# Splitting three cg products of the C mixer and joining the runs of high matmuls

## The edit

Three of the eight cg products (channels 1, 3 and 5) become split products. In channels 1 to 6 TensorE issues the highs of all split products of a channel first, and then their lows; in the even channels plain cg stands ahead of them. ScalarE and VectorE take up the three more slabs in the same order as the others, so the order in which the buffers of w_hi and w_lo are used shifts by one slab from channel 1 on. Channels 0 and 7 keep their order.

```diff
--- before.py
+++ after.py
@@ -136,10 +136,18 @@
 
 
 SPLIT_KINDS = ("up", "down", "hx", "bg")
+SPLIT_CG = (1, 3, 5)
+
+
+def is_split(key):
+
+    return key[0] in SPLIT_KINDS or key[0] == "cg" and key[1] in SPLIT_CG
+
+
 W_SCALE, H_SCALE = 2.0 ** 18, 2.0 ** -6
 SUM_SCALE = 1 / (W_SCALE * H_SCALE)
 F16_MAX = 65504.0
-SPLIT_PRODUCTS = [key for key in ORDER if key[0] in SPLIT_KINDS]
+SPLIT_PRODUCTS = [key for key in ORDER if is_split(key)]
 SPLIT_SLABS = sorted({t // 8 for key in SPLIT_PRODUCTS
                       for t in range(FIRST_TILE[key], FIRST_TILE[key] + K_TILES[key[0]])})
 SPLIT = {n: s for s, n in enumerate(SPLIT_SLABS)}
@@ -734,6 +742,15 @@
 
             ffn(0)
             for c in range(KD):
+                if 0 < c < KD - 1:
+                    joined = [("cg", c)] * (c in SPLIT_CG) + [("hx", c), ("bg", c)]
+                    if c not in SPLIT_CG:
+                        product(("cg", c), main(NORM_AT[2]), T - NORM_AT[2])
+                    for key in joined:
+                        highs(key, x_split, range(KD))
+                    for key in joined:
+                        lows(key, x16, range(KD))
+                    continue
                 product(("cg", c), main(NORM_AT[2]), T - NORM_AT[2],
                         (lambda k: pe.wait_ge(xg_ready, KD * 2 + k + 1)) if c == 0 else None)
                 split_product(("hx", c), x_split, x16, *(x_there(2) if c == 0 else ()))
@@ -953,6 +970,9 @@
             ffn(0)
             next_norm(2, ("down", 0))
             for c in range(KD):
+                if c in SPLIT_CG:
+                    split_highs("cg", c)
+                    read_low("cg", c)
                 split_highs("hx", c)
                 read_low("hx", c)
                 split_highs("bg", c)
@@ -1467,7 +1487,11 @@
             for c in range(KD):
                 q = UNIT_C + c
                 unit_free(q)
-                scaled(c_gate[:, q % DEPTH3, :], "cg", c)
+                if c in SPLIT_CG:
+                    split_lows("cg", c)
+                    scaled_split(c_gate[:, q % DEPTH3, :], "cg", c)
+                else:
+                    scaled(c_gate[:, q % DEPTH3, :], "cg", c)
                 scaled_split(c_val[:, q % DEPTH3, :], "hx", c)
                 split_lows("hx", c)
                 dve.wait_ge(cin_ready, c + 1)
```

## What the kernel has to compute

```python
def mixer_c(h, past_c, w_in, conv_w, w_out):
    z = h @ w_in
    bg, cg, hx = jnp.split(z, 3, axis=-1)
    hc, new_past_c = causal_dwconv(cg * hx, past_c, conv_w)
    return (bg * hc) @ w_out, new_past_c
...
        h = rmsnorm(x, norm_mix[l])
...
            y, pc = mixer_c(h, past_c[i], w_in_c[i], conv_c_w[i], w_out_c[i])
            new_c.append(pc)
        x = x + y
```

## The kernel as it stood

| what | us |
|---|---|
| time, median of 3 runs | 359.12 (357.66 to 360.84) |
| the profiled execution, its own time | 358.62 |
| span of its slowest core, core 3 | 356.5 |
| PE busy / PEld busy | 345.6 (97%) / 329.5 (92%) |
| DVE busy | 281.5 (79%) |
| ACT busy | 216.7 (61%) |
| POOL busy | 158.3 (44%) |

### Profiler output for the unedited kernel

One profiled execution on the slowest core, in us unless ns is written; L12 is line 12 of the kernel. 1 busy time (PEld: TensorE's weight loads), 2 busy tenths in 40 slices (PEclk: granted clock), 3 DMA queues, 4 the chain that ended last, 5 costly groups with the idle time before them and its releaser, 6 DMA issues.

```text
span 356.5 us, 8930 instructions; the slowest of 8 cores (353.6 to 356.5 us)
## 1 busy us (share of the span) xinstructions
PE 345.6 (97%) x3124; PEld 329.5 (92%) x3124; DVE 281.5 (79%) x734; ACT 216.7 (61%) x491; POOL 158.3 (44%) x350
## 2 busy tenths in 40 slices
PE   7999999989999999999999999999999999999993
PEld 7995599979999999999999999999999999998992
DVE  4298985348988889889995898573999899889982
ACT  4187724853665665678984453184566656669850
POOL 1259971444732432331324544463784536560210
PEclk9999999979999999999999999999999999999997
DMA  7999999975999999999999999879999999999101
GB/s 191 316 334 332 341 330 319 342 255 201 280 282 312 274 325 324 315 342 343 336 320 315 328 313 313 307 217 306 369 327 313 319 309 325 315 301 331 71 2 62
DMA packets 30174, 103.00 MB, mean 289 GB/s; under 512 B 4561, under 2 KB 5457, under 8 KB 30033
## 3 DMA queue, kind: packets, MB, share of 16 engines
q1 hardware_dynamic: 28224, 100.49, 87.1%
q10 hardware_dynamic: 1906, 1.95, 2.0%
HBM read 101.58 MB, written 0.84 MB: 287 GB/s over the span
## 4 chain that ended last, share of the span: by engine, by line
PE 83%; DVE 7%; issue 4%; DMA 2%; POOL 1%; ACT 1%; SPq 0%; POOLq 0%; DVEq 0%; ACTq 0%
PE psum L502 39%; PE psum L518 23%; PE psum L532 11%; DVE late L1320 5%; PE psum L631 4%; PE psum L565 4%; DMA ring<-slabs 2%; PE psum L582 1%; POOL sumsq L1060 1%; DVE x_all L1420 1%; PE psum L648 1%; DVE x L1358 1%; ACT w_hi L835 0%; POOL x_split L1069 0%; SPq L457 0%
## 5 line engine op out<-in xcount | busy, mean ns | idle before, releaser
L502 PE MATMUL psum<-xg,ring 128*128 128x138 f32 (+3 forms) x1024 | 137.3, 288 | 0.8 <-DMA ring<-slabs 0.5
L502 PEld LDWEIGHTS psum<-xg,ring 128*128 128x128 f32 x1024 | 128.0, 192 | 2.3 <-DMA ring<-slabs 1.0
L1320 DVE SCALAR_TENSOR_TENSOR late<-ring,w_hi 128x1024 f16<-128x1024 f32 x104 | 128.1, 1252 | 0.0
L835 ACT ACTIVATE w_hi<-ring 128x1024 fp32r<-128x1024 f32 x104 | 106.1, 1046 | 0.0
L518 PE MATMUL psum<-x_split,w_hi 128*128 128x272 f32 (+1 forms) x480 | 75.8, 299 | 1.2 <-POOL x_split L1069 1.2
L518 PEld LDWEIGHTS psum<-x_split,w_hi 128*128 128x128 f32 x480 | 63.7, 190 | 1.6 <-ACT w_hi L835 1.1
L1076 POOL TENSOR_TENSOR result<-silu,factor 128x104 f32<-128x104 f32 (+1 forms) x44 | 19.2, 436 | 78.2 <-ACT silu L931 68.6
L518 PE MATMUL psum<-hidden,w_hi 128*128 128x272 f32 (+1 forms) x352 | 50.5, 293 | 0.0
L518 PEld LDWEIGHTS psum<-hidden,w_hi 128*128 128x128 f32 x352 | 45.3, 189 | 0.0
L874 ACT ACTIVATE conv_out<-conv_in,const 128x136 f32<-128x136 f32 (+1 forms) x52 | 20.9, 401 | 34.8 <-DVE conv_in L1337 33.6
L532 PE MATMUL psum<-x,late 128*128 128x136 f16 (+1 forms) x480 | 39.6, 225 | 0.0
(11 more groups left out here) (118 smaller groups left out, 422.0 us busy)
## 6 DMA issues: line engine op xcount, KB each, us to landing
ring<-slabs SPq DMA_DIRECT2D x184, 512.0 KB, 7.1
late<-slabs SPq DMA_DIRECT2D x4, 512.0 KB, 19.7
mix_w<-mix ACTq DMA_DIRECT2D x1, 828.0 KB
hv<-xv_in SPq DMA_DIRECT2D x1, 768.0 KB, 12.4
x_all<-x_in SPq DMA_DIRECT2D x4, 168.0 KB, 3.6
ln_v_rows<-lnv ACTq DMA_DIRECT2D x1, 384.0 KB, 7.7
y<-hv SPq DMA_DIRECT2D x1, 268.0 KB, 2.1
const<-consts ACTq DMA_DIRECT2D x1, 258.0 KB, 8.7
```

What stands on the lines that cost most here:

```text
L502: last = nc.tensor.matmul(psum[:, bank(*key), 0:n], tile(FIRST_TILE[key] + k), rhs(k), start=k == 0, stop=k == ks - 1)
L835: nc.scalar.activation(w_hi[:, s % SPLIT_DEPTH, :], slab(n), ACT.Copy, scale=W_SCALE).then_inc(w_hi_ready, 1)
L1320: dve.scalar_tensor_tensor(w_lo[:, i, :], slab(SPLIT_SLABS[s]), W_SCALE, w_hi[:, i, :].bitcast(F32), ALU.mult, ALU.subtract).then_inc(w_lo ...
```

## Forecast, written ahead of the run

The C stage was taken as bound by TensorE, with VectorE hardly less loaded. Added VectorE work delays channel 5's bg about 3.4 us, channels 6 and 7 return 0.15: 359.1 + 3.3 = 362.4, shaded to 362.0 us, range 359.7 to 364.0.

## Timing with the edit

Run time went up by 1.3%.

The kernel took 363.61 us (median of 4 runs, 363.18 to 364.09) beside 359.49 us for the kernel before (4 runs, 357.66 to 360.84). The ratio is put at 1.0126, with a 95% interval from 1.0079 to 1.0173: slower by a little over 1%, and the medians are 4.1 us apart. The profiled execution's slowest core, again core 3, has a span of 360.9 us, against 356.5.

The account below looks back on a forecast made before the run.

Parts of the forecast that it names:

- What bounds the stage: C stage: TensorE bounds it at 4.95 us a channel; VectorE, repeating in 4.91 us, is hardly less loaded.
- TensorE's saving: C stage: about 0.4 us in channels 1, 3, 5 and perhaps 0.15 us in each of six channels, 2 us in all.
- Which way the cost goes: Split channels: the low pass behind the previous factor ends 1.4 us after that factor begins; bg's 0.5 us of lows follow.
- What VectorE waits for in even channels: Channels 2, 4, 6: hx's lows stand behind bg's highs, so VectorE gets hx later and waits some 0.6 us.
- A split channel takes 5.6 us instead of 4.9: VectorE, split channels: a 1.22 us low pass and about 0.3 us second pass are added; 0.71 us idle absorbs part.
- The sum: Two channels take 10.7 us instead of 9.9; channel 5's bg ends about 3.4 us later; 359.1 + 3.3 = 362.4 us.
- The odds: Whole kernel: chances of faster by over 1% 0.04, within 1% 0.58, slower by over 1% 0.38.
- slacks not looked for: Whole kernel: small slacks may hide some of the loss, so 362.4 us was shaded to 362.0.
- the case held likeliest, within 1%: Whole kernel: time within 1% of the kernel before, chance 0.58.

## Looking back

### Why the prediction missed the size of the loss

The main cause of the outcome is VectorE's work per channel in the C stage (the mixer of the second layer, timed from the first highs of hx in channel 0 to the first matmul of outc). VectorE's period, from the instruction that ends one channel (factor) to the one that ends the next, went from 4.91 to 6.18 us in a channel with a split cg. TensorE got lighter by 2.8 us over the kernel and had to wait for the low weights that VectorE makes. With each of the three extra low passes cut by 0.93 us (2.8 us in all) and all else kept, the stage fell by 2.7 us, from 43.4 to 40.65, and the kernel from 363.6 to 361.1 us; before the change they were 38.5 and 359.5 us.

- **What bounds the stage: right.** TensorE was thought to bound it, at 4.95 us a channel, with VectorE hardly less loaded at 4.91. The rows named for it add up to 4.89 (1.91 and twice 0.99 and 0.50); the trace repeats every 4.95 us. TensorE's saving was thought worthless for that reason. With the highs joined and no cg split, the kernel took 359.2 us beside 359.4, and the stage was 0.15 to 0.3 us shorter: that is what a shorter path on TensorE buys.
- **Which way the cost goes: right.** The extra low pass was seen behind the previous channel's factor, with bg's lows behind it. The trace has TensorE idle for 1.44 us there, three times. With the split alone, in the old order of matmuls, the kernel took 363.9 us: the order is not to blame. With the passes made one slab earlier 1.4 us of the stage's 4.9 came back and 3.5 stayed, so it is the amount of work and not only its place.
- **What VectorE waits for in even channels: right in kind, smaller in size.** The joined highs were to bring hx 0.6 us late; the wait was 0.34 to 0.36 us, and the channel took 5.17 us. Without the joined order the stage was about 0.5 us shorter.
- **"A split channel takes 5.6 us instead of 4.9": this is the step that failed.** It took 6.18. The pass and the second addition were in the sum, at 1.22 and 0.3 us (they cost 1.14 and 0.33). But 4.91, 1.22 and 0.3 less the whole 0.71 us of VectorE's idle time give 5.7: all of that idle time, and a little more, was counted as free. Only 0.20 us of it were, and 0.51 us stayed. The idle time is a wait for conv_in, GpSimd's product of cg and hx. GpSimd can't begin it before VectorE has scaled hx (c_val), and the added work stands ahead of c_val. So it pushes c_val, conv_in and the wait back together. From c_val to the instruction that waited it was 2.46 us before and 2.26 after; with the extra pass cut by 0.93 us it was 2.29, and the wait 0.52.
- **What the wait is made of.** Behind c_val VectorE makes a low pass of 1.22 us, and a GpSimd instruction of 32 columns that starts beside it lasts until the pass ends. In the kernel after that is the first conv_in instruction, at 1.17 us, against 0.25 with no pass beside it. In the kernel before it was the last instruction for the previous channel's hv (the gated result that outc reads), at 1.22 us against 0.24 to 0.34 after the change, and conv_in came behind it:

```profile
207.83 1.22 POOL L1078 TENSOR_TENSOR hv<-conv_out,factor 128x32 f32<-128x32 f32 x1
...
209.01 0.25 POOL L1112 TENSOR_TENSOR conv_in<-c_gate,c_val 128x32 f32<-128x32 f32 x1
209.23 0.40 POOL L1114 TENSOR_TENSOR conv_in<-c_gate,c_val 128x104 f32<-128x104 f32 x1
```

So GpSimd was held up in both kernels. The extra pass did not bring that in; it let GpSimd finish hv earlier, which is where the 0.20 us came from. With the pass behind c_val cut in four, conv_in's first instruction took 0.37 us and the wait was gone, but the four parts took 1.70 us instead of 1.22 and a split channel still 6.06. The Trainium skill, on the page "SBUF — State Buffer", section "Who interferes with whom", says that a VectorE instruction with two inputs in SBUF contends with a GpSimd instruction that reads SBUF, through a lock that one of them holds while the other is blocked. The pass reads ring and w_hi, both in SBUF, and the trace agrees, with 1.17 us against 0.25.

- **The sum.** Forecast were 10.7 us for two channels and 3.3 us in all; measured were 11.35 (6.18 and 5.17) and 4.9 for the stage, on core 3. From channel 0's factor to channel 4's VectorE went from 19.67 to 22.69 us, 3.0 more, where the forecast of two pairs of channels had 1.6. The end of channel 5's bg matmuls moved from 0.2 to 2.1 us behind that last factor, 2.0 more, since the extra pass stands between; the forecast had 1.8 for it. Channels 6 and 7 gave back 0.06, not 0.15.
- **The odds.** The sum said 362.4 us and was shaded to 362.0 for slacks not looked for; no run shows such a slack. The kernel came out at 363.6 us, inside the range, but the case held likeliest, within 1%, was not the one that came.

### What to carry to other kernels

When work moves from the engine that sets the pace to another, lay out the second engine's whole period, not its busy share: VectorE was busy for 79% of the kernel and had 0.7 us free per channel where 1.5 us were added. Idle time that waits for another engine's answer is not free for work that stands ahead of the question: here 0.51 of 0.71 us moved back with it and stayed. See also what that answer waits for: here the second engine's own long pass held up the other's short instruction. If a cost is suspected, shorten it by a known amount and see whether the time follows one for one.

### What the runs showed of the hardware that was not expected

In the profiled execution of the kernel after, on cores 1, 5 and 6, TensorE's granted clock fell in channel 2, right behind the waits for low weights of 0.78 and 1.44 us in channel 1. The view by windows of core 5 (busy us and number of instructions by engine, then the granted clock, the DMA share and GB/s):

```profile
192.00:196.00 4.00, 1.79 (x26) 1.44 (x25) 3.97 (x10) 3.76 (x7) 1.59 (x3) 1.00 0.99 338
196.00:198.00 2.00, 2.00 (x13) 2.00 (x12) 1.59 (x3) 0.00 (x0) 1.49 (x3) 0.61 1.01 365
198.00:200.00 2.00, 2.00 (x11) 2.00 (x10) 1.86 (x5) 1.52 (x3) 0.10 (x1) 0.54 0.60 238
200.00:202.00 2.00, 2.00 (x22) 1.94 (x21) 0.66 (x3) 0.00 (x0) 0.73 (x3) 1.00 0.64 63
```

Granted clocks of 0.61 and 0.54 in the middle rows mean 1.2 GHz for most of those 4 us; before and after it is 2.4 GHz. The plain cg product there took 3.46 us instead of 2.07, and the C stage 45.0 us on these three cores instead of 43.4 on the other five. They did not set the kernel's time in that execution, as core 3 came to the stage over 2 us later than they did. The kernel with the pass cut in four showed the same on three cores (44.5 to 44.7 us instead of 43.0). With the split alone, where the waits are spread over more and shorter gaps (4.0 us in nine, not 5.1 in four, on core 0), no core's stage was longer than 42.96 us. So, as far as one profiled execution of each kernel can show it, waits have a second price, paid on some cores and not on others. The Trainium skill, on the page "TensorE: Matmul & The Clock Gate", section "What's actually happening", says that the gate is set by how busy TensorE has been of late. The trace agrees in so far as the fall stands behind 4 us in which core 5's TensorE was busy for only 1.79 us. But core 0 was busy for the same 1.79 us of the same 4 and kept 2.4 GHz, and so did four more cores with the same waits. Why three cores fell and five did not stays open.
